# Softmax of the attention done on VectorE for two score units at a time instead of one

### Which function is being tuned?

```python
def attend_latent(q, k, v, k_ctx, v_ctx):
    k_all = jnp.concatenate([k, k_ctx], axis=1)
    v_all = jnp.concatenate([v, v_ctx], axis=1)
    ...
    def one_block(q_blk):
        s = jnp.einsum('bqkgd,bskd->bkgqs', q_blk, k_all).astype(jnp.float32) * ATTN_SCALE
        p = jax.nn.softmax(s, axis=-1).astype(v_all.dtype)
        return jnp.einsum('bkgqs,bskd->bqkgd', p, v_all)
...
def attend_context(q, k, v):
    s = jnp.einsum('bqkgd,bskd->bkgqs', q, k).astype(jnp.float32) * ATTN_SCALE
    p = jax.nn.softmax(s, axis=-1).astype(v.dtype)
    o = jnp.einsum('bkgqs,bskd->bqkgd', p, v)
    return o.reshape(q.shape[0], q.shape[1], ATTN_W)
...
def first_block(...):
    for layer in range(DEPTH):                      # DEPTH = 2
        last = layer == DEPTH - 1
        ...                                         # swiglu, norms, projections
        ax = attend_latent(qx, kx, vx, kc, vc)      # 256 queries, 512 keys, 8 heads of 64
        x = x + mx[5][:, None] * merge_mixers(ax, ...)
        ...
        if not last:
            ac = attend_context(q_heads(qc, q_gain[layer]), kc, vc)   # 256 queries, 256 keys
            ...
```

### What was edited?

One call on VectorE now does what two did. `maxima` waits until the scores of both units of a pair are there, reduces both banks in one instruction (128 x 2 x 512 elements, or 128 x 2 x 256), multiplies both maxima by their scales in one instruction and then counts up by two. `normalise` waits until both units have their row sums, takes both reciprocals in one instruction, and scales the two units one after the other. In the loop the order also changes: before, it was normalise(2p-2), maximum(2p), normalise(2p-1), maximum(2p+1); after, it is maxima of pair p and then normalise of pair p-1.

```diff
--- before.py
+++ after.py
@@ -1910,13 +1910,14 @@
                 units = attn_units(l)
                 n = len(units)
 
-                def normalise(u):
-                    nk = len(units[u][5]) * P
-                    one = slice(u, u + 1)
-                    dve.wait_ge(exp_ready, c["att"] + u + 1)
-                    link(dve.reciprocal(srs[:, one], ssm[:, one]))
-                    dve.tensor_scalar(prob[:, u % 4, 0:nk], prob[:, u % 4, 0:nk], srs[:, one], None,
-                                      ALU.mult).then_inc(prob_ready, 1)
+                def normalise(pair):
+                    nk = len(units[2 * pair][5]) * P
+                    both = slice(2 * pair, 2 * pair + 2)
+                    dve.wait_ge(exp_ready, c["att"] + 2 * pair + 2)
+                    link(dve.reciprocal(srs[:, both], ssm[:, both]))
+                    for u in range(2 * pair, 2 * pair + 2):
+                        dve.tensor_scalar(prob[:, u % 4, 0:nk], prob[:, u % 4, 0:nk], srs[:, u:u + 1], None,
+                                          ALU.mult).then_inc(prob_ready, 1)
 
                 def o_lower(g):
                     _, s, t, *_ = units[4 * g]
@@ -1925,15 +1926,16 @@
                     dve.tensor_tensor(nl[:, t, part], bank(4 + g % 2, S), nh[:, t, part].bitcast(F32),
                                       ALU.subtract).then_inc(o_lo, 1)
 
-                def maximum(u):
-                    g, s, t, h2, qt, kts = units[u]
+                def maxima(pair):
+                    g, s, t, _, qt, kts = units[2 * pair]
                     nk = len(kts) * P
-                    q = qcol(l, t, s, qt, h2)
-                    one = slice(u, u + 1)
-                    dve.wait_ge(s_done, c["att"] + u + 1)
-                    link(dve.tensor_reduce(smx[:, one], ps[:, S_BANK[u % 4], 0:nk], AX.X, ALU.max))
-                    dve.tensor_tensor(snm[:, one], smx[:, one], qscale[:, 1, q:q + 1],
-                                      ALU.mult).then_inc(nmax_ready, 1)
+                    q = qcol(l, t, s, qt, 0)
+                    both = slice(2 * pair, 2 * pair + 2)
+                    b = S_BANK[2 * pair % 4]
+                    dve.wait_ge(s_done, c["att"] + 2 * pair + 2)
+                    link(dve.tensor_reduce(smx[:, both], ps[:, b:b + 2, 0:nk], AX.X, ALU.max))
+                    dve.tensor_tensor(snm[:, both], smx[:, both], qscale[:, 1, q:q + 2],
+                                      ALU.mult).then_inc(nmax_ready, 2)
 
                 def second_dft(s):
 
@@ -1944,17 +1946,13 @@
 
                 w = mix_w(l)
                 pool_at, fft_at = side_banks(l)
-                maximum(0)
-                maximum(1)
+                maxima(0)
                 second_dft(0)
                 normalise(0)
-                normalise(1)
-                maximum(2)
-                maximum(3)
+                maxima(1)
                 if w == T:
                     second_dft(1)
-                normalise(2)
-                normalise(3)
+                normalise(1)
                 for m in range(2):
                     dve.wait_ge(side_hi, 4 * l + m + 1)
                     dve.scalar_tensor_tensor(out=nl[:, 4 + m, 0:w], in0=bank(pool_at + m, w),
@@ -1966,14 +1964,12 @@
                     dve.tensor_tensor(nl[:, 6 + m, 0:w], bank(fft_at + m, w), nh[:, 6 + m, 0:w].bitcast(F32),
                                       ALU.subtract).then_inc(side_lo, 1)
                 for pair in range(2, n // 2):
-                    for u in (2 * pair, 2 * pair + 1):
-                        if pair > 2:
-                            normalise(u - 2)
-                        maximum(u)
+                    maxima(pair)
+                    if pair > 2:
+                        normalise(pair - 1)
                     if pair >= 5 and pair % 2:
                         o_lower(pair // 2 - 2)
-                normalise(n - 2)
-                normalise(n - 1)
+                normalise(n // 2 - 1)
                 o_lower(n // 4 - 2)
                 o_lower(n // 4 - 1)
                 c["att"] += n
```

### Where does the old version spend its time?

How to read it: one execution, slowest core, us unless ns; L and a number is a source line. 1 busy time by engine, 2 the same in 40 slices (tenths; PEclk the granted TensorE clock), 3 DMA queues, 4 the chain that set the end, 5 groups by cost and what they waited for, 6 DMA issues and landing times. The chain is left out here.

```text
span 2879.9 us, 45663 instructions
## 1 busy us (share of the span) xinstructions
PE 2773.6 (96%) x17738; PEld 2475.4 (86%) x17738; DVE 1794.8 (62%) x2373; ACT 1186.0 (41%) x1717; POOL 197.6 (7%) x224
## 2 busy tenths in 40 slices
PE   7999999999999999999999988999999999998998
PEld 4888877778888788887789988999899999998998
DVE  4777545677752577723755478765575677569764
ACT  3232233543221323222554455545554445455543
POOL 0000012000000000001100023002100000013000
PEclk9999999999999999999999999999999999999999
DMA  6555422135552255533245533555355556543553
GB/s 247 190 181 189 153 97 74 33 120 181 185 166 96 85 185 183 188 103 105 74 172 185 189 122 123 171 191 180 121 175 192 173 184 211 191 157 106 167 194 125
DMA packets 120371, 443.70 MB, mean 154 GB/s; under 512 B 13440, under 2 KB 14848, under 8 KB 119616
## 3 DMA queue, kind: packets, MB, share of 16 engines
q1 hardware_dynamic: 119248, 431.38, 45.7%
q0 software_dynamic: 1008, 10.75, 1.0%
HBM read 441.03 MB, written 1.05 MB: 154 GB/s over the span
## 5 line engine op out<-in xcount | busy, mean ns | idle before, releaser
L1631 DVE TENSOR_TENSOR wlo<-raw,whi 128x1024 fp32r<-128x1024 f32 x672 | 828.4, 1236 | 611.1 <-ACT whi L1161 608.4
L1161 ACT ACTIVATE whi<-raw 128x1024 fp32r<-128x1024 f32 x672 | 706.9, 1054 | 670.4 <-PE ps L521 626.3
L519 PE MATMUL ps<-nh,whi 128*128 128x512 f32 (+1 forms) x1696 | 620.0, 366 | 19.3 <-DVE nl L1696 17.3
L520 PE MATMUL ps<-nl,whi 128*128 128x512 f32 (+1 forms) x1696 | 614.2, 362 | 0.0
L521 PE MATMUL ps<-nh,wlo 128*128 128x512 f32 (+1 forms) x1696 | 613.4, 362 | 0.0
L519 PE MATMUL ps<-bh,whi 128*128 128x256 f32 x1664 | 481.9, 290 | 10.6 <-DVE bl L1718 7.5
L520 PE MATMUL ps<-bl,whi 128*128 128x256 f32 x1664 | 472.1, 284 | 0.0
L521 PE MATMUL ps<-bh,wlo 128*128 128x256 f32 x1664 | 471.8, 284 | 0.0
L519 PEld LDWEIGHTS ps<-nh,whi 128*128 128x128 f32 x1696 | 323.9, 191 | 83.6 <-issue 29.4
L521 PEld LDWEIGHTS ps<-nh,wlo 128*128 128x128 f32 x1696 | 324.0, 191 | 49.1
L520 PEld LDWEIGHTS ps<-nl,whi 128*128 128x128 f32 x1696 | 324.2, 191 | 47.3 <-issue 0.5
(11 more groups left out here) (221 smaller groups left out, 3200.7 us busy)
## 6 DMA issues: line engine op xcount, KB each, us to landing
raw<-stream SPq DMA_DIRECT2D x800, 512.0 KB, 3.4
head<-stream SPq DMA_DIRECT2D x8, 1024.0 KB, 15.2
gates_w<-gate_in POOLq DMA_DIRECT2D x2, 3328.0 KB, 12.9
cst<-cst_in POOLq DMA_DIRECT2D x2, 1280.0 KB, 5.8
X<-x_in SPq DMA_DIRECT2D x1, 2048.0 KB, 8.2
out<-X SPq DMA_DIRECT2D x8, 128.0 KB, 2.0
fftw<-fftw_in POOLq DMA_DIRECT2D x2, 256.0 KB, 5.8
ws<-ws_in POOLq DMA_DIRECT2D x1, 512.0 KB, 4.1
```

Of the source, the lines that this page charges most:

```text
L519: pe.matmul(dst, w1, rhs_hi, start=start, stop=False)
L520: pe.matmul(dst, w1, rhs_lo, start=False, stop=False)
L1161: act.activation(whi[:, at % RING, :], raw[:, n % RING, :], ACT.Copy).then_inc(w_hi_ready, 1)
L1631: dve.tensor_tensor(wlo[:, r, :], raw[:, PLACE["main", at] % RING, :], whi[:, r, :].bitcast(F32), ALU.subtract).then_inc(w_ready, 1)
```

### How long did it take before?

| what | value |
|---|---|
| time, median of 3 runs | 2881.19 us (2880.64 to 2881.92) |
| the profiled execution | 2881.92 us, its span 2879.9 us |
| TensorE matmul busy | 2773.6 us, 96% of the span |
| TensorE weight load busy | 2475.4 us, 86% |
| VectorE busy | 1794.8 us, 62% |
| ScalarE busy | 1186.0 us, 41% |
| GpSimd busy | 197.6 us, 7% |
| granted TensorE clock, mean | 0.985 of full speed |
| layer 0, 510 to 530 us (attention): TensorE, VectorE, ScalarE busy | 19.98, 17.54, 17.54 us of 20 |
| layer 1, 1424 to 1434 us (attention): TensorE, VectorE, ScalarE busy | 10.00, 8.86, 9.50 us of 10 |

### What was expected?

The prediction took TensorE to bound both attentions, with VectorE slack; a new loop of waits adds 3.3 us in layer 1 and 7.8 in layer 0, layer 1's start 0.9: +12 us, 2893 us, 8 times in 10 between 2888 and 2896.5.

### Faster or slower?

Change in run time: +0.54%.

The changed kernel took 2895.69 us (median, 2892.68 to 2899.09, 6 runs) against 2881.16 us (2878.64 to 2881.92, 6 runs): 14.5 us more. The ratio is 1.0054, with an interval of 1.0045 to 1.0064, that is 13 to 18 us. The prediction was 2893 us, between 2888 and 2896.5: slower, as forecast, but by about 3 us more than forecast. The median lies inside the range; 1.0054 times the 2881.16 us of before is 2896.7 us, just outside it. The profiled execution of the changed kernel took 2893.26 us with a span of 2891.3 us, one of the shorter ones: of 27 executions of the changed kernel on record (2892.48 to 2899.12 us, median 2897.71, the six among them) only six took less than 2893.5 us, and these had a mean granted clock of 0.986 or 0.987, the other 21 one of 0.981 to 0.985.

A forecast was written before the change was run, and what follows sets the result against it.

The forecast's parts named there:

- TensorE is the bound, VectorE has slack: In both attentions TensorE sets the pace, gaps 0.2 to 0.3 us; about 0.4 us a pair saved on VectorE gains nothing.
- The time of 2871 us, had VectorE been the bound: Strongest opposing case: 0.4 us saved on each of 24 pairs gives about 2871 us; faster by over 0.2% had chance 0.04.
- The loop: Layer 1, scores through maxima, scaling and transposes to next scores: 3.9 us against 3.26, +0.65 for five pairs, 3.3 us.
- the forecast of 7.8 for layer 0: Layer 0, same loop: +1.3 for three pairs, about 0.7 and 0.5 for three each, others nearly nothing: 7.8 us.
- The start of layer 1's attention: Where layer 1's first transposes wait for VectorE, a loss of about 0.9 us.
- The stage behind gives nothing back: The stage after the attention is bound by TensorE and recovers none of the loss.

### Why was the prediction right in kind and short in size?

The forecast said that the time would rise by 12 us to 2893 us, because the new order of VectorE's list closes a loop of waits; it rose by 14.5 us between the medians (2881.16 to 2895.69 us), and by the ratio of 1.0054 by 15.6 us. The mechanism was right. What failed is the size of the sum: the two attentions were to lose 11.1 us and lost 13.9, because the ends of the attentions had no term and a turn of the loop was summed to 3.91 us where it took 4.00. A further part was put at nothing, the stretches of low granted clock, which come in some executions and not in others.

- **The main cause** is the place of the scaling, not the size of the instructions. VectorE now scales unit 2p-2 only behind the maxima of pair p, which wait for pair p's scores; TensorE must transpose that unit before it issues the scores of pair p+1. With the single instructions of the kernel before and only this order changed, the kernel took 2896.86 us against 2881.08 us, as much as the whole change costs, and a pair of 512 keys in layer 1 took 4.15 us in place of 3.26. With the merged reduction kept, but the scalings single again and the first of a pair ahead of it, a pair took 3.27 us and the kernel 2886.55 us. The place alone doesn't bring the time back: with the scaling of both units ahead of the maxima but still in one call, the maxima wait for both exponents, a pair took 4.67 to 4.94 us and the kernel 2911.02 us.
- **"TensorE is the bound, VectorE has slack": right.** The change took 4.8 and 2.1 us of work off VectorE in the two attentions, and they became 9.4 and 4.5 us longer. The time of 2871 us, had VectorE been the bound, did not come near.
- **The loop: right in its links, short by 0.09 us a turn.** It was summed to 3.91 us and took 4.00. The link from the start of the merged reduction to the multiply was taken as its duration, 1.22 us; it was 1.33, the duration and 0.11 us until the multiply, which waits for it, starts. Behind a reduction of a single unit that gap is 0.03 to 0.04 us, so the rest belongs to the merged one. The others came within 0.04 us (1.21 us from the scores to the reduction against 1.17; 0.64 us from the scaling to the transposes against 0.49 + 0.15). Over all intervals of scores in both attentions the forecast came out 1.6 us too low. In layer 0 the four intervals of scores grew by 0.82, 1.39, 0.58 and 0.07 us, where 0.7, 1.3, 0.5 and nothing were forecast. (Three times the first three is 7.5 us; the 0.3 us that the forecast of 7.8 for layer 0 left for everything else came out at 0.4, the first pairs included.)
- **The ends of the attentions were left out of the sum.** The stretch from the last scores to the first matmul behind layer 1's attention went from 9.06 to 10.45 us: 1.39 us, 0.74 of it the last turn of the loop and 0.65 us more. In layer 0 the end cost about 0.5 us more. With single instructions and only the order changed, the same stretch of layer 1 grew by its longer turn alone (0.89 us), so the 0.65 us there come from the merged call; in layer 0 it still grew by 0.4 us, and what costs that stays open. In the merged call the scaling of the last pair waits for both exponents, so TensorE can't start with the first unit of it while ScalarE does the second: the last eight transposes of layer 1 come in one block, behind one reciprocal that waited 1.47 us for ScalarE. The ends, 1.2 us together, and the intervals, 1.6 us, are the 2.8 us by which the attentions, forecast at 11.1 us, came out at 13.9.
- **The start of layer 1's attention: right.** 0.9 us were forecast, and the stretch went from 9.02 to 9.94 us. With the first two pairs alone merged it took 9.93 us, and the kernel's time did not move measurably (ratio 1.0, 0.999 to 1.001).
- **"The stage behind gives nothing back": right for the attention's loss, with a spread of its own.** The two profiled runs of the changed kernel differ by 4.3 us, with first attentions of 50.66 and 50.63 us. The difference is 1.4 us in the second attention, where in one of them the granted clock was 0.62 for 4 us, 1.4 us between the attentions, and 1.4 us behind the second. The forecast had no term for this. Of 27 executions of the changed kernel the six under 2893.5 us had a mean granted clock of 0.986 or 0.987, the others, up to 2899.12 us, one of 0.981 to 0.985. The two attentions and the stretch ahead of layer 1's grew by 14.8 us, where 12 were forecast; that this is so near the 14.5 us between the medians is in part chance, as the rest of the span moved by some us from run to run. How much of the change's cost in an average execution is low clock stays open.

The Trainium skill (Perfetto Trace Analysis, Optimizing Scalar/DVE Operations) says that grouping operations into larger ones can raise throughput if the engine is saturated, and that where ScalarE or VectorE is not saturated but makes bubbles on other engines, breaking instructions up may let work finish sooner. The trace agrees that VectorE was not saturated and that the merging won nothing: its busy time in the first attention fell from 34.88 to 30.05 us, and TensorE's wait for the scaling rose to 4.5 us in the second attention alone. The runs show that breaking up is not enough by itself: with single instructions throughout and the new order the kernel took 2896.86 us, while with the merged scaling put ahead of the maxima, splitting it and moving its second half behind them took the kernel from 2911.02 to 2886.55 us. The Trainium skill (VectorE: DVE Perf Modes, The perf-mode tier table) gives tensor_reduce only the 1x mode. The same page of the Trainium skill (Specifications) gives VectorE 0.96 GHz; by that 1024 columns, one a cycle, would take 1.07 us, an estimate. The traces agree in the slope: 256 more columns cost 0.27 us (415 to 683 ns), 1024 columns took 1.22 us, and one merged reduction saves only about 0.15 us.

### What carries over to other kernels?

Before merging two small instructions of an engine that is not the bound, write down the order of its list and follow each wait once round through the other engines: what counts is the longest loop per turn, not the engine's busy time. Here the same merged maxima gave 3.27, 4.00 or 4.7 to 4.9 us a pair, by where the scalings stood and what they waited for. Work that feeds the bounding engine belongs ahead of work that waits for it; if instructions are to be merged, merge the one that nobody needs early and leave those that release the next block single, and look at the ends of the loop as well.

### What did the runs show of the hardware?

On VectorE, the multiply that waits for the 1.22 us reduction started 0.11 us behind its end (1443.02 to 1444.35), while the reciprocal, which doesn't wait for the multiply, started before that one's 0.16 us were over (1444.35 to 1444.43). The gap is not the same for every pair of instructions: behind the single reductions of the kernel before the multiply started 0.03 to 0.04 us after the end, and the scaling as much behind its reciprocal, but behind the merged reduction 0.09 to 0.11 us, with 1024 columns and with 512. No run says why. A sum of durations along a chain falls short by such gaps.

The granted clock of TensorE fell in the attention in some runs and not in others. In the second profiled run of the change it was 0.62 from 1434 to 1438 us, after TensorE had waited 2.77 us for VectorE just before (1.85 us in the kernel before); of the two levels, 1.2 and 2.4 GHz, that is mostly the lower one. In the first profiled run the same wait of 2.77 us was followed by a clock of 1.00:

```profile
1430.95 0.42 PEld L880 LDWEIGHTS ps<-ident,prob 128*128 128x128 f32 x4 [2.77 <-DVE nl L1958]
```

The Trainium skill (TensorE: Matmul & The Clock Gate, What's actually happening) says that the throttled state is the default and that activity releases it. That low stretches came with TensorE's waits fits it (0.89 over the first attention of the run with the longest loop), but the same wait came with different clocks, also in other kernels: with the scalings single around the merged maxima 0.66 for 5 us followed it, with only the first two pairs merged 1.00. What decides it stays open.
